# Gated delta rule in a transformer stack: value transposes behind the state product, last half chunk of the gate projection behind the corner's second product

**Profile.** One profiled execution on the slowest core, in us unless ns is written; L12 is line 12 of the kernel. 1 busy time (PEld: TensorE's weight loads), 2 busy tenths in 40 slices (PEclk: granted clock), 3 DMA queues, 4 the chain that ended last, 5 costly groups with the idle time before them and its releaser, 6 DMA issues.

```text
span 1570.3 us, 24780 instructions
## 1 busy us (share of the span) xinstructions
PE 1462.8 (93%) x9948; PEld 964.3 (61%) x9948; DVE 569.0 (36%) x1245; ACT 417.5 (27%) x894; POOL 108.9 (7%) x127
## 2 busy tenths in 40 slices
PE   6998999999898799999799999999999769999998
PEld 3554777776665577777477777778765454333333
DVE  2233322233233232222346555665552341111124
ACT  3222321221222322211233344443431311111112
POOL 2000000000000000000030222112210000000001
PEclk9999999999999799999899999999999979999999
DMA  8332444442511344443442033321331359999960
GB/s 281 107 120 101 167 157 141 141 140 89 194 75 60 128 134 160 160 145 122 129 126 82 18 94 95 96 70 28 122 121 54 158 202 398 416 420 420 419 274 27
DMA packets 114409, 250.93 MB, mean 160 GB/s; under 512 B 5088, under 2 KB 83040, under 8 KB 101904
## 3 DMA queue, kind: packets, MB, share of 16 engines
q1 hardware_dynamic: 113568, 247.34, 43.8%
q0 software_dynamic: 752, 2.29, 0.5%
HBM read 244.34 MB, written 1.08 MB: 156 GB/s over the span
## 4 chain that ended last, share of the span: by engine, by line
PE 83%; ACT 6%; DVE 6%; issue 2%; DMA 2%; SPq 0%; DVEq 0%; POOL 0%
PE wb L885 19%; PE acc L904 10%; PE wb L1289 7%; PE wb L783 6%; PE wb L1006 5%; PE acc L861 4%; PE wb L1326 4%; PE wb L1075 4%; PE acc L1312 4%; PE wb L1011 3%; PE acc L1128 2%; PE acc L1135 2%; PE acc L1403 2%; PE wb L786 1%; PE wb L1273 1%
## 5 line engine op out<-in xcount | busy, mean ns | idle before, releaser
L885 PE MATMUL wb<-hT,W 128*128 128x256 f32 x1408 | 308.0, 379 | 0.6 <-DVE hT L1827 0.6
L885 PEld LDWEIGHTS wb<-hT,W 128*128 128x128 f32 x1408 | 267.4, 190 | 45.1 <-issue 9.6
L904 PE MATMUL acc<-W,work 128*128 128x512 f32 x352 | 154.8, 592 | 2.1 <-DVE work L1915 2.1
L1006 PE MATMUL wb<-hT,W 128*128 128x256 f32 x512 | 126.3, 393 | 2.6 <-DMA W<-in_gdn_w_in_dram 2.6
L904 PEld LDWEIGHTS acc<-W,work 128*128 128x128 f32 x352 | 66.7, 190 | 78.4 <-issue 77.3
L1289 PE MATMUL wb<-W,work 128*64 128x512 f32 x512 | 112.7, 592 | 0.0
L1503 ACT ACTIVATE work<-work,cols 128x256 f32<-128x256 f32 x88 | 48.0, 592 | 218.5 <-DVE work L1895 218.3
L1006 PEld LDWEIGHTS wb<-hT,W 128*128 128x128 f32 x512 | 94.5, 193 | 16.4 <-DMA W<-in_gdn_w_in_dram 3.0
L783 PE MATMUL wb<-W,hT 128*128 128x384 f32 x256 | 90.7, 505 | 11.3 <-DMA W<-in_att_heads_dram 11.3
L1895 DVE TENSOR_TENSOR work<-wb,work 128x512 f32<-128x512 f32 x44 | 30.4, 691 | 166.2 <-PE wb L885 156.1
L1289 PEld LDWEIGHTS wb<-W,work 128*64 128x64 f32 x512 | 37.1, 137 | 72.0 <-issue 71.9
(11 more groups left out here) (347 smaller groups left out, 2089.7 us busy)
## 6 DMA issues: line engine op xcount, KB each, us to landing
W<-in_experts_gate_up_dram SPq DMA_DIRECT2D x64, 1024.0 KB, 11.2
W<-in_w_up_dram SPq DMA_DIRECT2D x44, 1024.0 KB, 7.6
W<-in_w_down_dram SPq DMA_DIRECT2D x22, 1024.0 KB, 5.0
W<-in_gdn_w_in_dram SPq DMA_DIRECT2D x16, 1024.0 KB, 9.4
wide<-in_experts_down_dram SPq DMA_DIRECT2D x16, 1024.0 KB, 12.0
work<-in_experts_down_dram SPq DMA_DIRECT2D x16, 1024.0 KB, 12.1
W<-in_att_heads_dram SPq DMA_DIRECT2D x24, 512.0 KB, 6.5
W<-in_gdn_w_in_dram SPq DMA_DIRECT2D x16, 512.0 KB, 5.3
```

The costliest lines, as they stand in the source:

```text
L885: ins = pe.matmul(wb[:, bank, half * T:(half + 1) * T], w[:, kt, f * P:(f + 1) * P], hT[:, kt, :], start=kt == 0, stop=kt == KT - 1)
L904: ins = pe.matmul(all_acc[2 * t + n], aT[:, s, f, t * P:(t + 1) * P], w_down(s)[:, f, n * 512:(n + 1) * 512], start=False, stop=False, ski ...
L1006: ins = pe.matmul(wb[:, tile // 2, tile % 2 * T:(tile % 2 + 1) * T], w[:, k, tile % 2 * P:(tile % 2 + 1) * P], hT[:, k, :], start=k == 0, ...
```

**Timings so far.**

| | before |
|---|---|
| time, median of 3 runs | 1573.6 us (1573.33 to 1573.93) |
| profiled execution, time | 1572.14 us |
| profiled execution, span | 1570.3 us |
| mean granted TensorE clock | 0.975 |
| TensorE busy | 1462.8 us, 93% of the span |
| VectorE busy | 569.0 us, 36% |
| ScalarE busy | 417.5 us, 27% |
| GpSimd busy | 108.9 us, 7% |
| chain that ended last | PE 83%, ACT 6%, DVE 6%, issue 2%, DMA 2% |

**Computes.**

```python
def _gated_delta_rule(q, k, v, beta, g):
    # S_t = exp(g_t)(I - b_t k_t k_t^T) S_{t-1} + b_t k_t v_t^T ; o_t = S_t^T q_t
    gc = cumsum(g); decay = exp(where(incl, gc_i - gc_j, -inf))
    lhs = eye + (kb @ k.T) * decay * (1 - eye)
    u = solve(lhs, v * beta); w = solve(lhs, kb * exp(gc))
    # per chunk: v_new = u - w @ S ; o = q_dec @ S + attn @ v_new ; S = S * g_last + k_dec.T @ v_new

def _gdn_mixer(x, w_in, conv_w, a_log, dt_bias, norm_w, w_out):
    qkv, z, ab = split(x @ w_in)
    q, k, v = split(silu(_dwconv(qkv, conv_w)))     # then q and k are l2-normalised
    o = rule(q, k, v, forward) + reversed(rule(reversed inputs))
    return (_rms(o) * norm_w * silu(z)) @ w_out
```

**Change tried.** The chunk count done early goes from 8 to 7, so that 17 chunks are left for a step. The last of them, which completes the gate z, is issued behind the corner's second product and the norm product. The four value transposes go behind the state product, and ScalarE evacuates them after the state. The step's last early fill is one item shorter.

```diff
-                early = 8
+                early = 7
...
                     ins.then_inc(gd.g, 1)
-                    fill(len(chunks), 1)
+                    fill(1, 1)
                     pe.wait_ge(gd.yev, 11 * i + 10)
...
                     ins.then_inc(gd.yg, 1)
                     if more:
                         norms(i + 1)
+                        fill(len(chunks), 0)
                     else:
                         mix(1)
...
                     if more:
                         decay_sums(i + 1)
-                        turn_values(i + 1)
                     else:
                         mix(2)
...
                     ins.then_inc(gd.s, 1)
-                    if not more:
+                    if more:
+                        turn_values(i + 1)
+                    else:
                         mix(1)
...
                     if more:
                         first_inverse(i + 1)
-                        fill_early(4, 0)
+                        fill_early(3, 0)
...
                         ztanh(i + 1)
                         norms(i + 1)
-                        values(i + 1, 1 - s)
                     act.wait_ge(gd.s, i + 1)
                     act.activation(Sst[:].rearrange("p d v c -> p (d v c)"), acc[:, 1, :], ACT.Copy)\
                         .then_inc(gd.sev, 1)
                     if more:
+                        values(i + 1, 1 - s)
                         decays(i + 1)
```

**Estimate beforehand.** TensorE, 93% busy, was taken to wait each step for ScalarE's state evacuation and VectorE's first level. Seven steps at +1.0 us less 1.8 us for the output item gave +5.2 us: 1578.8 us, range 1575.5 to 1582.0.

**Outcome.** About level: a run takes 0.35% more time than it did.

| | before | changed |
|---|---|---|
| median, six runs of each | 1573.74 us (1572.2 to 1574.41) | 1578.97 us (1577.78 to 1580.14) |
| profiled execution, time | 1572.14 us | 1578.77 us |
| profiled execution, span | 1570.3 us | 1576.9 us |
| mean granted TensorE clock | 0.975 | 0.974 |

The ratio is 1.0035, with a 95% interval of 1.0022 to 1.0048. The changed kernel is slower by 5.2 us; the interval is 3.5 to 7.6 us.

What follows compares the result with a forecast made beforehand.

Steps and rivals of the forecast that it cites:

- The gate's tanh starts 1.5 us later: ScalarE's queue, each of seven steps: gate's last chunk ends near 854.5, so the tanh and all behind it start 1.5 us later.
- The two terms from which 1.5 was worked out: TensorE ahead of the gate's end: norm product's 0.9 us of issue from 852.50, then the last chunk's four records, 1.13 us.
- The value evacuation leaves the queue ahead of the state, and 0.5 us with it: ScalarE's queue ahead of the state's copy: the value copy's 0.5 us leave it in each step.
- the rival by which it costs: Follow-up rival on ScalarE: the moved value evacuation is the cost, slower by up to the whole 5 us; no chance given.
- The two make +1.0 us a step: State on ScalarE: later tanh and removed value copy bring it 1.0 us later, +7.0 us over seven steps.
- The transposes on TensorE save nothing by themselves: TensorE ahead of the state's use: the transposes leave a stretch that doesn't end last, so they save nothing.
- The early chunk taken out gives nothing back: TensorE ahead of the first-level wait for VectorE: 0.9 us taken out, the wait grows in its place, nothing back.
- The output item gives 1.8 us back, once: Step seven's tail: one output item moves ahead of the 3.7 us wait for the last outputs, -1.8 us.
- The sum: Whole kernel: seven steps at +1.0 us and the output item's -1.8 us, together +5.2 us.
- The way to the other side: ScalarE not held up by the later gate: state 0.5 us earlier in seven steps, 1568.3 us; chance of faster 0.09.

**Why the prediction was right.**

The prediction was 1578.8 us, and 1578.97 was measured. That the two agree to 0.2 us is luck, as the interval of the difference is 3.5 to 7.6 us; the steps below are what bears the prediction out. The main cause of the loss is that the gate's last projection chunk, placed behind the corner's second product, held up ScalarE by 1.5 us in each of seven steps, and everything behind it in its queue, the state's evacuation among it.

- *The gate's tanh starts 1.5 us later.* It had started at 853.01 in the tail that was read and started at 854.52 afterwards, behind 1.54 us of idle time that the trace puts down to that chunk. The chunk itself ended 3.1 us later (854.49 for 851.35), but for 1.6 us of that the tanh had stood behind the corner's evacuation in any case. From there to the state's copy ScalarE has no gap before or after, so the whole 1.5 us arrived. The two terms from which 1.5 was worked out were each off by 0.1 us and balanced: the norm product took 0.97 us of TensorE and not 0.9, the chunk 1.03 us and not 1.13. With this chunk moved and nothing else, a step went from 49.69 to 51.20 us, and the kernel took 1585.8 us against 1573.3. With the chunk put back in the otherwise changed kernel it took 1569.2 us. The Trainium skill, in "PSUM — Partial Sum Buffer", section "Engine vs sequencer instructions", calls ScalarE's queue strict FIFO; by that rule nothing behind the tanh can pass it. The trace agrees: in the 1.54 us no other instruction of ScalarE ran.
- *The value evacuation leaves the queue ahead of the state, and 0.5 us with it.* Moved alone, the transposes and their evacuation made a step 0.49 us shorter (49.20 us) and the kernel 0.9986 of its time. So this part gains, and the rival by which it costs, because the evacuations behind it come later, is refuted.
- *The two make +1.0 us a step.* The parts measured alone add up to 1.51 - 0.49 = 1.02 us; the changed kernel's step was 1.04 us longer.
- *The transposes on TensorE save nothing by themselves.* The state product was over 0.8 us before ScalarE reached its copy, with the transposes already behind it, and with the transposes and their evacuation moved alone the step gained 0.49 us, the 0.48 us of the evacuation and nothing for the transposes. The prediction had no term for VectorE, whose product for the gate's SiLU also waits for the tanh (1.80 us in the changed kernel) and stands ahead of what the state product reads. TensorE's state product began to wait for it, 1.3 us over six steps. That cost nothing, as this path ended 0.8 us before ScalarE's, but with the gate's chunk where it is, 0.8 us is also the most that a shorter queue on ScalarE could still have gained a step.
- *The early chunk taken out gives nothing back.* It stood ahead of the first level of the next step, where TensorE waits for VectorE, and VectorE is behind the output normalisation. In the trace before, VectorE waited 4.28 us for ScalarE's normaliser of the outputs, scaled and gated them from 874.32 on, and only then, at 875.66, began the evacuation for which TensorE waits. The wait grew from 2.0 to 7.2 us over six steps: 5.2 us, the 6 x 0.87 us that were taken out. With only this part of the change the kernel took 0.9995 of the time before, with an interval of 0.9985 to 1.0005, and the same 7.2 us. (That kernel has two chunks ahead of the corner's second product, which cost it 0.26 us in each of seven steps, and the output item of the next point gave 1.7 us back; the two cancel.) Work taken out ahead of a wait turned into the wait.
- *The output item gives 1.8 us back, once.* One item of the output product moved from the seventh step's tail to ahead of the wait for the last outputs. The wait for the last outputs fell from 3.7 to 2.0 us in all three kernels with seven early chunks and stayed at 3.7 in the others: 1.7 us, so this term was right within 0.1 us.
- *The sum.* 7 x 1.04 - 1.7 = 5.6 us; from the first step's norm product to the last outputs the trace has 389.6 - 384.1 = 5.5 us more, and the medians 5.2 us. The profiled executions differ by 6.6 us; the other 1.1 us lie behind the last outputs, in a stretch that took 333.5 to 335.4 us in the traces of six kernels (the two of this change and four with parts of it), and whose granted clock was 0.96 where it took 333.5 and 333.7 us and 0.95 where it took 334.7 to 335.4; in the steps it was 1.00 in all six. So they don't look like the change's.
- *A step has three places where TensorE stands idle for others, and not two.* The prediction named two of them, the state's use and the first level. The third, in the kernel before as well, is 0.5 us for VectorE at the corner's second product, 3.6 us over seven steps; the change left it at 3.6, so the sum didn't need it.
- *The way to the other side*, that the gate's later end would not hold ScalarE up, didn't come about: ScalarE ran back to back from the tanh to the state's copy before, so there was no slack to take it.

Two loads of function tables weigh in that queue. In the changed kernel's trace they took 1.28 us each, 2.6 of the 4.7 us between the starts of the tanh and the state's copy. Each instruction behind a load started 1.30 us after the load's start (855.13 and 856.43, 857.13 and 858.43), and the load 0.01 us after the end of the instruction ahead. The Trainium skill, in "ScalarE: Activation LUTs", section "What ACT_TABLE_LOAD costs", puts a load at about 1283 ns with a drain of about 1380 ns on top; the 1.28 us agree, but no such drain is seen here on either side of a load, so in this queue a load costs 1.3 us.

One thing stays open. The kernel with only the gate's chunk moved was 12.5 us slower by its median, while its trace holds 10.5 us in the steps. That trace is of the fastest of its four runs, 1583.54 us at a granted clock of 0.976; at the same clock the kernel before took 1572.76 and 1573.59 us, which is 10.8 and 10.0 us less. But its run at 0.974 took 1586.99 us where the kernel before took 1571.53 to 1574.31, so the clock doesn't account for all of it, and four runs don't settle the rest. The kernel with the chunk put back was 4.1 us faster by its median and 2.8 by the ratio of the runs, with 3.4 in its trace, inside the interval of 1.3 to 4.4. Neither bears on the sign or on the cause.

**What to carry to other kernels.**

Before a product is moved to fill idle time on TensorE, look at who reads its result and what stands behind that reader in its own queue: here 0.9 us of filler, issued 3.1 us later, delayed its reader by 1.5 us and, through it, a state copy that TensorE waited for. Of a bundle of moves, price each by the wait that it touches; here the value evacuation behind the state gained 0.5 us a step, the early chunk was worth nothing, and the gate's chunk behind the norm product lost 1.5, so that the bundle without this last move took 0.9982 of the time before. And work that is taken out ahead of a wait for another engine gives nothing back, unless that engine's chain gets shorter or starts earlier too. The exception here was the output item: it was taken out where TensorE itself ended last, so that the last step began earlier for both engines, and it was done in the wait at the end instead.

**What was unexpected.**

The corner's second product is bound by VectorE and not by what TensorE does ahead of it. With one chunk there TensorE still waits 0.54 us. With none, the product started no earlier, and its wait just went from 3.6 to 11.0 us over seven steps. With two, the wait was gone and a step took 0.26 us more. So this place takes one chunk of 0.87 us and about 0.5 us of filler more free of charge in each step, and nothing is gained by taking filler away from it.
